# Rotation tables moved behind the weight sums, and their stores moved to the weight queue

**Trace summary.** The page is one execution under the profiler, slowest core; times in us unless marked ns, Lnnn a source line. Parts: engine busy times, 40 slices in busy tenths (PEclk is TensorE's granted clock), DMA queues, the critical chain, the costliest instruction groups (busy, mean ns, idle before and its releaser), DMA issues.

```text
span 1695.3 us, 23595 instructions
## 1 busy us (share of the span) xinstructions
PE 1624.9 (96%) x9069; PEld 1378.7 (81%) x9069; DVE 1102.4 (65%) x1774; ACT 724.2 (43%) x1158; POOL 357.8 (21%) x849
## 2 busy tenths in 40 slices
PE   6489999999999999989999999999999999999997
PEld 5478888888877787768888888788887899999886
DVE  6988666686655676746333335646756687777877
ACT  5455333323344767645222222225225444444554
POOL 2011777777751111111111011000010000000000
PEclk8789999999999999999999999999999999999999
DMA  8922233344365677677776878758884235555664
GB/s 350 388 75 100 90 106 109 100 137 140 109 173 201 173 162 141 190 162 215 195 193 223 199 193 226 202 167 231 245 225 124 87 124 185 179 185 181 197 189 142
DMA packets 173377, 297.20 MB, mean 175 GB/s; under 512 B 31713, under 2 KB 110929, under 8 KB 169938
## 3 DMA queue, kind: packets, MB, share of 16 engines
q1 hardware_dynamic: 137490, 223.34, 40.0%
q0 software_dynamic: 20864, 65.02, 17.1%
q10 hardware_dynamic: 14912, 7.34, 1.7%
HBM read 277.84 MB, written 80.73 MB: 212 GB/s over the span
## 4 chain that ended last, share of the span: by engine, by line
PE 85%; DVE 7%; DMA 4%; ACT 2%; issue 2%; POOL 0%; SPq 0%; ACTq 0%; POOLq 0%; DVEq 0%; PEldq 0%
PE bank L2193 26%; PE bank L2194 26%; PE bank L2195 25%; DVE ada L1416 2%; PE bank L2556 1%; PE bank L2374 1%; PE bank L2529 1%; DMA raw<-in_fox_out 1%; DVE htok L1400 1%; PE bank L2685 1%; DMA yfm<-y_scratch 1%; DVE w_lo L1313 1%; DMA u_scratch<-us 1%; PE bank L2233 1%; DMA ada<-in_ada_w 1%
## 5 line engine op out<-in xcount | busy, mean ns | idle before, releaser
L2193 PE MATMUL bank<-hh,w_hi 128*128 128x512 f32 (+1 forms) x1440 | 519.0, 360 | 4.2 <-POOL hl L2188 2.4
L2194 PE MATMUL bank<-hl,w_hi 128*128 128x512 f32 (+1 forms) x1440 | 515.5, 358 | 0.0
L2195 PE MATMUL bank<-hh,w_lo 128*128 128x512 f32 (+1 forms) x1440 | 515.4, 358 | 0.0
L1313 DVE TENSOR_TENSOR w_lo<-raw,w_hi 128x1024 fp32r<-128x1024 f32 x320 | 374.0, 1180 | 197.8 <-ACT w_hi L843 192.4
L843 ACT ACTIVATE w_hi<-raw 128x1024 fp32r<-128x1024 f32 x320 | 325.4, 1021 | 390.8 <-DMA raw<-in_dn 120.6
L2193 PEld LDWEIGHTS bank<-hh,w_hi 128*128 128x128 f32 x1440 | 272.9, 190 | 46.0 <-POOL hl L2188 3.2
L2195 PEld LDWEIGHTS bank<-hh,w_lo 128*128 128x128 f32 x1440 | 272.9, 190 | 39.7
L2194 PEld LDWEIGHTS bank<-hl,w_hi 128*128 128x128 f32 x1440 | 273.1, 190 | 38.3
L2193 PE MATMUL bank<-w_hi,hid 128*128 128x512 f32 x352 | 138.5, 393 | 0.0
L2194 PE MATMUL bank<-w_lo,hid 128*128 128x512 f32 x352 | 137.1, 390 | 0.0
L2195 PE MATMUL bank<-w_hi,hid 128*128 128x512 f32 x352 | 137.1, 389 | 0.0
(11 more groups left out here) (353 smaller groups left out, 2598.1 us busy)
## 6 DMA issues: line engine op xcount, KB each, us to landing
raw<-in_up SPq DMA_DIRECT2D x94, 512.0 KB, 3.5
raw<-in_dn SPq DMA_DIRECT2D x55, 512.0 KB, 4.6
ada<-in_ada_w SPq DMA_DIRECT2D x24, 1024.0 KB, 8.3
v_v_scratch<-in_up POOLq DMA_DIRECT2D x30, 768.0 KB, 7.6
v_scratch<-in_dn POOLq DMA_DIRECT2D x24, 704.0 KB, 6.3
raw<-in_fox_in SPq DMA_DIRECT2D x32, 512.0 KB, 4.5
raw<-in_up SPq DMA_DIRECT2D x57, 256.0 KB, 2.9
raw<-in_s_w SPq DMA_DIRECT2D x24, 512.0 KB, 4.0
```

Source lines behind the costliest of these rows:

```text
L1313: dve.tensor_tensor(w_lo[:, n % RING, 0:w], raw[:, n % RING, 0:w], w_hi[:, n % RING, 0:w].bitcast(F32), ALU.subtract).then_inc(lo_done, 1)
L2193: pe.matmul(dst, w_h, r_h, start=first, stop=False, skip_group_check=True)
L2194: pe.matmul(dst, w_h, r_l, start=False, stop=False, skip_group_check=True)
L2195: return pe.matmul(dst, w_l, r_h, start=False, stop=last, skip_group_check=True)
```

**Timings so far.**

| what | before |
|---|---|
| median of three runs | 1697.45 us |
| profiled execution's own time / its span | 1697.45 us / 1695.3 us |
| TensorE matmul busy | 1624.9 us (96%) |
| VectorE busy | 1102.4 us (65%) |
| ScalarE busy | 724.2 us (43%) |
| GpSimd busy | 357.8 us (21%) |
| DMA moved | 297.20 MB, mean 175 GB/s |
| chain of waits | PE 85%, DVE 7%, DMA 4% |

**Reference program.**

```python
x = x + g1 * rms_norm(pool_mixer(...)); x = x + g2 * rms_norm(conv_ffn(...))     # block 1
m = fox_mixer(h, ...)       # block 2: forgetting attention, 16 heads, then swiglu
m = s5_mixer(h, ...)        # block 3: grouped complex-diagonal state space, then swiglu

def s5_mixer(...):
    a_re = mag * jnp.cos(lam_im * dt)
    a_im = mag * jnp.sin(lam_im * dt)
    ...
    _, _, x_re, x_im = lax.associative_scan(_complex_linear_combine, ...)
def swiglu(h, w_gate, w_up, w_down):
    return (jax.nn.silu(h @ w_gate) * (h @ w_up)) @ w_down
```

**Patch.** GpSimd no longer stores the tables; it raises a semaphore `turn_new_done`. SyncE stores table k behind the load of slot 76 + 2k, after a wait for that semaphore. The order of GpSimd's work changes: 24 of the 56 sums come first, one for each slot from a count of 21 (in the first up projection), then eight, one for each value slot, then the sixteen tables with the other 24 sums between them, one behind each table and a second one behind each odd one.

```diff
--- before.py
+++ after.py
@@ -476,6 +476,7 @@
         w3_in = [sem(f"w3_in{p}") for p in range(TABS // 2)]
         q2_in = [sem(f"q2_in{p}") for p in range(TABS)]
         turn_in = [sem("turn_in0"), sem("turn_in1")]
+        turn_new_done = sem("turn_new_done")
         turn_out = sem("turn_out")
         rotated = sem("rotated")
         ub_in = [sem(f"ub_in{i}") for i in range(2)]
@@ -715,11 +716,20 @@
                     for c in range(0, P, 2 * HEADS):
                         sp.dma_start(wf_raw[:, :, c:c + HEADS], dram["fox_f"]).then_inc(wf_in, 16)
                         sp.dma_start(bf_col[c:c + HEADS, :], dram["fox_bf"]).then_inc(wf_in, 16)
+            def turn_store(n):
+                if n % 2 == 0:
+                    k = n // 2
+                    sp.wait_ge(turn_new_done, k + 1)
+                    sp.dma_start(turn_dram[k // 2][:, :, 2 * (k % 2):2 * (k % 2) + 2, :], turn_new[:, :, :, :])\
+                      .then_inc(turn_out, 16)
+
             for j in range(KT):
                 for t, part in enumerate((0, 1, 3)):
                     load_fm(S_QKG + 3 * j + t, dram["fox_in"][4 * j + part])
+                    turn_store(3 * j + t)
             for idx in range(KT):
                 load_pairs(S_FO, idx, dram["fox_out"])
+                turn_store(3 * KT + idx)
                 if idx == RING:
                     sp.wait_ge(hs_mm, 2 * KT)
                     load_gains(2)
@@ -2087,8 +2097,7 @@
                     own.add(pool.tensor_tensor(t1, re[:, :, src], m_im, ALU.mult))
                     tt(t2, im[:, :, src], m_re, ALU.mult)
                     tt(im[:, :, dst], t1, t2, ALU.add)
-                pool.dma_start(turn_dram[k // 2][:, :, 2 * (k % 2):2 * (k % 2) + 2, :], turn_new[:, :, :, :])\
-                    .then_inc(turn_out, 16)
+                pool.sem_inc(turn_new_done, 1)
 
             def s5_parameters():
                 v = lambda k: s5s[:, k, :]
@@ -2176,11 +2185,17 @@
                     yield
 
             sums = up_sums()
+            for t in range(24):
+                pool.wait_ge(slot_mm, S_UP1 + 19 + t)
+                next(sums)
+            for t in range(KT):
+                pool.wait_ge(slot_mm, S_V + 1 + t)
+                next(sums)
             for k in range(PAIRS // 2):
                 turn_tables(k)
-            for t in range(UP_SUMS):
-                pool.wait_ge(slot_mm, S_V + 1 + (5 * KT - 5) * t // UP_SUMS)
                 next(sums)
+                if k % 2:
+                    next(sums)
             assert next(sums, None) is None
             weight_sums(S_UP2 + 2)
             for i in range(KT):
```

**After the run.** Run time went up by 4.4%.

The changed kernel takes 1768.38 us in the median (1761.46 to 1771.65), beside 1693.24 us for the kernel before in all its runs; the ratio is 1.044 (95% interval 1.0387 to 1.0491). It is slower, by 75 us. The profiled execution has a span of 1770.4 us, where before had 1695.3.

A forecast was written before the change was run, and what follows sets the result against it. TensorE was taken to bound the attention, with weight loads at its pace; table 0 near 549 us plus 297 us put slot 107 at about 846 us, +103 us, everything behind moving with it: 1801 us, range 1775 to 1835 us.

The forecast's parts named there:

- tables would gate the weight loads: In the attention, SyncE waits for table k ahead of slot 77 + 2k, so tables have to come every 15 us.
- the sums' new place would free nothing in front: In the first up projection, the sums moved there free nothing that TensorE waits for; no gain counted.
- The first table: Ahead of the attention's slot 77: behind eight sums from about 483 us, table 0 starts near 535 and is there near 549.
- The pace of the tables: In the attention, two tables take 39.5 us against 30 us of TensorE's work; the last follows 15 x 19.8 = 297 us later.
- The longer half of a pair: Behind every second table: 14 us of arithmetic, plus two weight sums with a wait for the first, 8.5 us.
- The shorter half: The table without sums behind it: 14 us of arithmetic and 3 us for the store.
- The 3 us for the store: Each table's store, now issued by SyncE in the attention, was put at about 3 us.
- the forecast's "13 to 15.4 us" for the kernel before: Arithmetic of one table in the kernel before, within 19.05 us from table to table, between 192.4 and 478.1 us.
- That everything behind would move by the same amount: Behind the attention: all work moves with slot 107, issued at about 846 us where it was at 742.8, +103 us.
- its 103 us: Delay of slot 107, the attention's last output slot: issued at about 846 us instead of 742.8.
- the base: The whole kernel's time before the change, taken as 1697 us.
- The strongest way to "not slower": Table arithmetic under 11 us absorbs the sums; a table each 15 us, time stays 1697 us; within 1%: 4%, faster: 2%.

**Why the prediction was right in its direction and too high in its size.**

**The cause of the measured loss.** The change put SyncE's stores of the rotation tables, each with a wait for GpSimd, into the one queue that also loads the weights, and at the same time moved the tables from a stretch in which nothing waited for them into the attention, behind and between weight sums. SyncE's queue waited 294.2 us for tables between 500 and 830 us and only 11.6 us for ring slots, and its last load of the attention went out 86.6 us later than before. With the stores alone put back on GpSimd's queue, everything else as changed, the kernel took 1691.1 us beside 1696.6 for the kernel before and 1768.4 for the changed one. With the late first table alone it took 1742.2 us, with the sums between the tables alone 1733.6.

**That tables would gate the weight loads, and that the sums' new place would free nothing in front: held.** Two loads go out behind each table for the whole attention, one behind the last. Up to the attention the changed kernel gains nothing: the load of slot 76, the first of queries and keys, is at 499.99 us, where it was at 496.46; these 3.5 us are less than the executions of the kernel before differ by (1688.41 to 1697.61). TensorE lost weights, and its clock fell with them: 0.84 instead of 1.00 between 524 and 682 us.

**The first table: the late start held, the exact hit is luck.** It was forecast for 549 us and the store went out at 549.37. But the table was to start near 535 us and take 14 us, and it started at 539.4 and took 10.0: two misses of 4 us that cancel. Eight sums stand ahead of it; the changed kernel issued them from 486.65 to 538.67 us. With those eight put behind the tables, the first store went out at 500.9 us and the kernel took 1733.6 us.

**The pace of the tables: the mechanism held, the size was off.** The forecast was 39.5 us for two tables, 15 x 19.8 = 297 us in all; it was 279.5 us. The longer half of a pair, with two sums and a wait, was 22.5 us as forecast, but as 13.3 us of arithmetic and 9.2 of sums, where 14 and 8.5 had been put down; that hit too is two small misses that cancel. The shorter half, arithmetic and store, was taken as 14 + 3 = 17 us and came to 15.25, 13.0 of it arithmetic. That is 8 x 1.75 = 14.0 us of the 17.5; the rest is that fifteen gaps are eight short ones and seven long ones, which the forecast took at one mean, rounded up. The 3 us for the store were taken from GpSimd's queue (2.9 us to landing); on SyncE's it lands in 2.1. The arithmetic of a table takes longer beside a busy VectorE, though not in proportion. Table 0 took 10.0 us (539.4 to 549.4), with VectorE busy for none of them. The first and last tables of the kernel before took 13.0 and 14.4 us with VectorE busy a good half of the time (0.56 and 0.53). Four in its middle, between 343 and 439 us, took 20.1 to 22.2 us, with VectorE busy 0.71 to 0.84; the forecast's "13 to 15.4 us" for the kernel before left these four out, though the mean of 19.05 us from table to table contains them. The Trainium skill says in "GPSIMD Engine Reference", under "Specifications", that GpSimd shares its SBUF interfaces with VectorE and contends with some of its instructions; these rows agree with it, but no run here varies VectorE's work alone.

**That everything behind would move by the same amount: this step failed.** The last output slot moved by 86.6 us, the span by only 75.1. From the traces, one execution of each kernel, 7.6 us come back in the second down projection. Between its load of the state-space matrices and the next projection's first load lie 1138.46 - 1021.50 = 117.0 us in the kernel before and 1209.76 - 1100.38 = 109.4 in the changed one. In the kernel before, TensorE stands in the middle of that stage until VectorE has written the tile `ya`, at 1102 us, and works 3.3 us longer than the changed kernel at the same matmuls, with a granted clock of 0.97 instead of 1.00:

```profile
PE bank L2369 <- DVE ya L1334: 3.9, 1, 3.9
PE bank L2369 <- issue: 0.4, 1, 0.4
```

These 4.3 us and the 3.3 us are the 7.6. The changed kernel has no such wait there. Its weight sums end with the stage's start instead of running through most of it, and the DMA share in the stage's first third is 0.43 instead of 0.82. That the sums made VectorE late is likely and not shown; the last section has what speaks for it and against it. Another 7.7 us had come back at the entry of the second up projection, whose eighth load has moved by only 78.9 us (798.05 to 876.93). Why is open: it is in part only that a load is issued at another distance ahead of its use, and with the stores on GpSimd the same stretch is 6 us shorter too (49.3 us instead of 55.3). Later stages take 3.8 us of it again. The forecast also added its 103 us to 1697.45 us, the median of three runs, where all four runs of before have 1693.24.

So of the miss of 1801 - 1768.4 = 32.6 us, 16.6 are that the last output slot went out at 829.4 us and not at 846, because the tables took less time, 11.5 what came back behind them, and 4.2 the base (the rest is rounding). Of the two steps that failed, the table's time is the larger. Either alone would have left the time above the forecast's lower end of 1775 us; both together don't.

**The strongest way to "not slower" didn't come.** It wanted a table every 15 us, the forecast's figure for two slots of TensorE's work, with the sums inside the arithmetic. That figure was read too low: from slot 76 to slot 107 the kernel before took 246.3 us for 31 slots, 15.9 us for two. With no sum between them the tables came every 16.0 us, about that pace, but 49 us had been lost before the first; that kernel took 1742.2 us. So it was the sums and the start that made the tables too slow, and their arithmetic alone hardly would have.

**What to carry to other kernels.**

A wait in a queue that prefetches holds back everything behind it. Before a producer's store goes into the weight queue, multiply the producer's real period (arithmetic, landing, and whatever else stands in its own program) by the number of stores, and compare it with the consumer's pace: 18.6 us against 15.9 us, and a late start, cost 75 us here, on work whose result nobody reads until some 380 us later. The same holds for the engine that produces: slow work put first in an engine's program delays all that stands behind it, as the 133.6 us show that TensorE lost when only the stores were moved. And when a trace says that TensorE waits for VectorE, look at whether VectorE itself was fed, and ask the load queue what it waited for.

**What the runs showed of the hardware that was not expected.**

The second down projection took 109.4 to 119.7 us, from the load of the state-space matrices to the next projection's first load, though its work is the same in all six kernels. The traces say where the time goes, but not for certain why. Beside the kernel's name stands how far into the stage the last weight sum was issued:

| kernel | last sum, us into the stage | stage | TensorE's wait for `ya` | TensorE busy, clock |
|---|---|---|---|---|
| changed | before it | 109.4 | 0 | 109.4, 1.00 |
| value sums behind the tables | before it | 110.5 | 0.9 | 109.6, 1.00 |
| stores on GpSimd | 46 | 109.5 | 0 | 109.5, 1.00 |
| before | 75 | 117.0 | 4.3 | 112.7, 0.97 |
| no sums between the tables | 115 | 119.7 | 7.0 | 112.7, 0.96 |
| only the stores moved | behind it | 113.5 | 3.8 | 109.7, 1.00 |

The whole difference is one wait of TensorE for VectorE's tile `ya` (with up to 0.5 us of issue) and, in two kernels, slower matmuls at a lower granted clock. The wait is 3.8 us or more where sums ran on beyond the stage's first 46 us, and there the slowest of the weight loads in the stage's first 80 us landed in 10.9 to 13.1 us, against 7.0 to 9.7 in the other three. So the sums seem to cost time only late in this stage, by holding up weight loads that VectorE's work waits for. It stays a correlation over six traces of one execution each: the cost doesn't grow with the amount of sums (3.8 us where they ran through the whole stage), and no run moved them alone.

A granted clock of 0.50 was measured in a 10 us window inside a wait of 24.5 us for weights, while the kernel with the stores on GpSimd, which has the same work and no such wait, held 1.00 from 524 to 756 us with GpSimd, VectorE and DMA all at work. What went with the lower clock was TensorE's idleness, not the load of its neighbours.
